# Two gate stripes torn between their token blocks, with the stick-breaking products half a chunk later in TensorE's order

**Profile.** The page is one execution under the profiler, slowest core; times in us unless marked ns, Lnnn a source line. Parts: engine busy times, 40 slices in busy tenths (PEclk is TensorE's granted clock), DMA queues, the critical chain, the costliest instruction groups (busy, mean ns, idle before and its releaser), DMA issues.

```text
span 1264.8 us, 14097 instructions
## 1 busy us (share of the span) xinstructions
PE 1211.1 (96%) x5905; PEld 595.1 (47%) x5905; DVE 295.5 (23%) x461; ACT 235.0 (19%) x316; POOL 225.6 (18%) x197
## 2 busy tenths in 40 slices
PE   8999999998999999999999997999999999999996
PEld 8987778887633333333333332333333333333332
DVE  3426263322421211121121112112211111121112
ACT  5473676344210000000000000000000010000001
POOL 6876758983000000000000000000000000000000
PEclk9999999999899999999999999999999999999999
DMA  8643436547799999999999999999999999999994
GB/s 309 201 141 126 166 101 212 196 160 303 289 387 389 427 428 429 425 430 428 425 428 428 427 428 426 428 427 428 428 427 428 427 427 428 428 427 427 428 427 201
DMA packets 53929, 452.01 MB, mean 357 GB/s; under 512 B 6604, under 2 KB 6696, under 8 KB 29128
## 3 DMA queue, kind: packets, MB, share of 16 engines
q1 hardware_dynamic: 53864, 451.06, 86.7%
HBM read 450.00 MB, written 1.05 MB: 357 GB/s over the span
## 4 chain that ended last, share of the span: by engine, by line
PE 67%; DMA 28%; DVE 2%; ACT 1%; issue 1%; POOL 0%; DVEq 0%; SPq 0%; ACTq 0%; POOLq 0%
PE ps L1068 23%; DMA ring<-in_w_down 14%; PE ps L693 11%; PE ps L1086 11%; DMA ring<-in_w_gu 11%; PE ps L678 7%; PE ps L1039 3%; PE ps L1009 3%; PE ps L990 3%; DMA kv_small<-in_w_down 3%; PE ps L1102 1%; PE ps L714 0%; PE ps L801 0%; PE ps L859 0%; DMA h<-in_x 0%
## 5 line engine op out<-in xcount | busy, mean ns | idle before, releaser
L433 POOL TENSOR_TENSOR w_parts<-ring,w_parts 128x512 fp32r<-128x512 f32 x162 | 215.8, 1371 | 63.9 <-ACT w_parts L1221 59.8
L1086 PE MATMUL ps<-ring,xbuf 128*64 128x512 f32 x752 | 170.1, 597 | 9.1 <-DMA ring<-in_w_down 9.1
L1068 PE MATMUL ps<-ring,nT 128*64 128x512 f32 x768 | 170.7, 595 | 6.9 <-DMA ring<-in_w_gu 6.9
L582 POOL TENSOR_SCALAR ss<-ss 128x2 f32<-128x2 f32 (+2 forms) x7 | 1.4, 193 | 969.3 <-ACT junk L1211 965.8
L1068 PE MATMUL ps<-ring,xs 128*64 128x512 f32 x768 | 171.5, 595 | 1.3 <-DMA ring<-in_w_gu 1.3
L1884 DVE TENSOR_SCALAR xbuf<-ps 128x512 f32<-128x512 f32 x32 | 22.1, 692 | 535.8 <-PE ps L1068 535.8
L693 PE MATMUL ps<-w_parts,xT_hi 128*128 128x512 f32 x352 | 112.0, 399 | 0.0
L1068 PEld LDWEIGHTS ps<-ring,nT 128*64 128x64 f32 x768 | 53.2, 137 | 114.4 <-issue 97.0
L1086 PEld LDWEIGHTS ps<-ring,xbuf 128*64 128x64 f32 x752 | 51.2, 137 | 115.3 <-issue 96.7
L1068 PEld LDWEIGHTS ps<-ring,xs 128*64 128x64 f32 x768 | 55.3, 137 | 105.5 <-issue 102.1
L1451 ACT ACTIVATE xbuf<-xbuf 128x512 f32<-128x512 f32 x32 | 20.2, 630 | 451.2 <-DVE xbuf L1884 451.2
(11 more groups left out here) (269 smaller groups left out, 1125.4 us busy)
## 6 DMA issues: line engine op xcount, KB each, us to landing
ring<-in_w_gu SPq DMA_DIRECT2D x96, 2048.0 KB, 31.1
ring<-in_w_down SPq DMA_DIRECT2D x46, 2048.0 KB, 33.0
kv_small<-in_w_gu SPq DMA_DIRECT2D x17, 2048.0 KB, 30.3
gates_xn<-in_w_gu SPq DMA_DIRECT2D x15, 2048.0 KB, 29.7
ring<-in_w_in SPq DMA_DIRECT2D x24, 1024.0 KB, 5.4
gates_xn<-in_w_down SPq DMA_DIRECT2D x9, 2048.0 KB, 34.6
kv_small<-in_w_down SPq DMA_DIRECT2D x7, 2048.0 KB, 35.2
ring<-in_w_ssd_out SPq DMA_DIRECT2D x4, 1024.0 KB, 5.1
```

Source lines behind the costliest of these rows:

```text
L433: ops.tensor_tensor(w_lo[:, m % SPLIT, c], ring_slot(m)[:, c], w_hi[:, m % SPLIT, c], ALU.subtract).then_inc(lo_ready[name], 1)
L1068: i = mm(ps[64 * half:64 * half + 64, 4 + q, :], xg[:, k, (j % GE) * SLOTS:(j % GE + 1) * SLOTS], w[:, q * FF + half * 512:q * FF + half * ...
L1086: i = mm(ps[64 * half:64 * half + 64, 6, :], actT[:, c, fh * 64:fh * 64 + 64], w[:, k % 4, half * 512:(half + 1) * 512], start=(k == 0), s ...
```

**Starting point.**

| what | us or share |
|---|---|
| median of three runs | 1266.23 us |
| the profiled execution, its time | 1266.91 us |
| the profiled execution, its span | 1264.8 us |
| TensorE busy | 1211.1 us, 96% |
| VectorE, ScalarE, GpSimd busy | 295.5, 235.0, 225.6 us |
| granted TensorE clock, whole span | 0.99 |
| chain that ended last: TensorE, DMA | 67%, 28% |
| DMA over the span | 357 GB/s |

**Computes.**

```python
proj = n @ w_in[i]
gates = jax.nn.sigmoid(proj[..., SPLIT_V:])          # 256 x 2048
...
logits = jnp.einsum('bhtd,bhsd->bhts', q_blk, kt).astype(jnp.float32) * scale
mask = key_pos[None, :] < q_pos[:, None]
log_beta = jax.nn.log_sigmoid(logits)
log_stay = jnp.where(mask, jax.nn.log_sigmoid(-logits), 0.0)
rev = lax.cumsum(log_stay, axis=3, reverse=True)      # the triangular products
after = jnp.concatenate([rev[..., 1:], jnp.zeros_like(rev[..., :1])], axis=-1)
w = jnp.where(mask, jnp.exp(log_beta + after), 0.0)
return jnp.einsum('bhts,bhsd->bthd', w.astype(vt.dtype), vt)   # the value products
```

**Change tried.** Each of four gate chunks is cut between its two token blocks, and `sb_stay` and `sb_values` are put into the cut: `sb_stay` comes half a chunk later and `sb_values` half a chunk later in the list of instructions. No instruction is added to or taken from the arithmetic. `chunk_used` is still raised after a chunk's second block only.

```diff
-            def stripe(n, src, parts=(0, 1), tr=None, tiles=None):
+            def stripe(n, src, parts=(0, 1), tr=None, tiles=None, blocks=range(TB)):
...
-                if n >= 2 and parts[0] == 0:
+                if n >= 2 and parts[0] == 0 and blocks[0] == 0:
...
-                        token_products(n, src, c, b0, tiles)
+                        token_products(n, src, c, b0, tiles, blocks)
...
-                i.then_inc(chunk_used if b == TB - 1 else xo_half, 1)
+                if b == TB - 1:
+                    i.then_inc(chunk_used, 1)
+                elif n == FIRST["xo"] + 1:
+                    i.then_inc(xo_half, 1)
...
+            first, second = range(1), range(1, TB)
             sb_logits(0)
             sb_logits(1)
             stripe(FIRST["gate"] + 1, xT, parts=(0,))
+            stripe(FIRST["gate"] + 1, xT, parts=(1,), blocks=first)
             sb_stay(0)
             sb_stay(1)
-            stripe(FIRST["gate"] + 1, xT, parts=(1,))
+            stripe(FIRST["gate"] + 1, xT, parts=(1,), blocks=second)
+            stripe(FIRST["gate"] + 2, xT, parts=(0,), blocks=first)
             sb_values(0)
             sb_values(1)
-            stripe(FIRST["gate"] + 2, xT, parts=(0,))
+            stripe(FIRST["gate"] + 2, xT, parts=(0,), blocks=second)
             sb_logits(2)
             sb_logits(3)
             stripe(FIRST["gate"] + 2, xT, parts=(1,))
+            stripe(FIRST["gate"] + 3, xT, parts=(0,), blocks=first)
             sb_stay(2)
             sb_stay(3)
-            stripe(FIRST["gate"] + 3, xT, parts=(0,))
+            stripe(FIRST["gate"] + 3, xT, parts=(0,), blocks=second)
+            stripe(FIRST["gate"] + 3, xT, parts=(1,), blocks=first)
             sb_values(2)
             sb_values(3)
             pe.wait_ge(normed, NORMED[TR_Y])
             pe.wait_ge(sb_min, 4)
             pair_transposes(xs, (0, 1))
-            stripe(FIRST["gate"] + 3, xT, parts=(1,))
+            stripe(FIRST["gate"] + 3, xT, parts=(1,), blocks=second)
             pe.wait_ge(sb_out, 4)
             pair_transposes(xs, (2, 3))
```

**Outcome.** The kernel needs nearly the same time, 0.42% less.

The kernel after took 1263.14 us, the median of ten runs (1261.68 to 1264.58); the kernel before, in ten runs beside it, 1268.78 us (1265.56 to 1271.88). The ratio is 0.9958, with a 95% interval of 0.9945 to 0.9971: between 3.7 and 7.0 us of 1268.78 us. The two profiled executions differ by 4.3 us (span 1264.8 us before, 1260.5 us after), and the trace can follow those microsecond by microsecond.

The account below looks back on a forecast made before the run. TensorE was taken to set the pace from 139 to 200 us, standing only for VectorE's masks; the experts are bound by DMA. Gains of 2.8 and 1.8 us sum to 4.6 us, giving 1261.6 us, range 1260.2 to 1264.4 us.

Parts of the forecast that it names:

- First pair: First two heads' `sb_stay` calls: half chunk fills the 2.86 us wait, TensorE stands 1.7 us at second mask; 2.8 us gained.
- The values: `sb_values` of the first pair: mask ready at 165.23 us, TensorE comes at 165.8 us, so no new wait.
- The clock: After the first wait: granted clock 0.52 for 3.4 us, 1.6 us of lost work; with the half chunk it stays up.
- The feared loss: At the first pair's second mask: the 1.7 us stand pulls the clock down again, 1.6 us more, giving 1263.2 us.
- Second pair: Second two heads: logits come 2.8 us earlier, ScalarE and VectorE follow, half chunk covers the whole 1.80 us wait.
- The way to the end: From the front to the end: gain reaches the experts, their DMA-bound stream moves forward whole, 4.6 us come off.
- the feared pace: After 190 us: GpSimd's low parts, following ScalarE's squares, give the 4.6 us back as a wait; about 1266 us.

**Why the prediction was right, and where one step was not.**

The forecast was 1261.6 us, from 1266.23, with a range of 1260.2 to 1264.4 us; the time was 1263.14 us. A half chunk is one token block's 12 matmuls, 2.8 us; a pair is two calls of `sb_stay`. The main cause of the gain is useful work put into TensorE's waits for VectorE's masks. From the first product of the second gate stripe to the first of the output projection the kernel took 53.93 us before and 49.33 us after, 4.60 us less, and 4.6 us was the forecast sum. With discarded matmuls in the first wait instead of useful ones, the same stretch took 53.92 us: keeping TensorE busy there is worth nothing, moving work is worth the whole.

- First pair, right. The half chunk fills the first wait, and the pair's end is set by the second mask, made at the same time as before. The forecast stand there of 1.7 us was 1.61 us, and the gates went on at 160.19 us (160.3 forecast, 160.26 before) with half a chunk less to do.
- The values, right. TensorE reaches them at 165.83 us with no wait. With the triangular products alone moved, a wait of 1.16 us stood there and the stretch gained 3.40 us: the move of the values protects 1.2 us.
- The clock, half right. It stayed up as forecast (1.00 against 0.52 from 155.0 to 158.4 us). The prediction counted 1.6 us of lost work at half clock among 6.3 us that were lost, and took it back by stopping the first pair's gain at 2.8 us. As a loss of its own it was worth nothing: the run with discarded matmuls kept the clock at full speed and gained 0.01 us, as the second mask set the end either way. The feared loss, that the new stand of 1.7 us pulls the clock down again and the kernel takes 1263.2 us, did not come: behind that stand, from 158.4 to 162.0 us, the clock was 1.00. That the time lies at 1263.14 us is a coincidence.
- Second pair, the step that failed: "the logits come 2.8 us earlier, ScalarE and VectorE follow", so that a wait of 1.80 us stays to be covered. VectorE followed by only 1.9 us. It has four normalising operations in its queue ahead of the second softplus, which run into GpSimd's low part and now take 1.4 to 1.5 us each (0.49, 0.49, 1.52 and 1.40 us before). With only the first pair's chunks cut, the wait at the second pair grew to 2.65 us and the stretch kept 1.87 us. So the terms are 1.9 us for the first pair and 2.7 us for the second, not 2.8 and 1.8. Their sum came out as forecast by luck: the half chunk (2.8 us) was just long enough to cover 2.65 us as well, which the prediction had not worked out.
- The way to the end, right. From the projection to the first expert the time is 134.22 us before and 134.65 after, so 0.4 us is given back, by the gather ahead of the first expert, which runs more at half clock (5.82 us at a granted clock of 0.63, against 5.34 us at 0.69). From the first expert to the end it is 930.40 and 930.35 us: the DMA stream moved forward whole, as far as single traces show it, for over all six kernels traced this length lies between 929.82 and 931.69 us. GpSimd's low parts, the feared pace, ended no wait of TensorE between 140 and 345 us.

The ten-run medians differ by 5.6 us and the traces by 4.3; the interval of 3.7 to 7.0 us holds both, and nothing in the traces explains more than 4.3. The kernel before is the more uneven one: 31 further runs of it lie between 1265.35 and 1272.13 us, with a median of 1266.79 us, 3.65 us above the kernel after. What its longer runs lose, no trace here shows. The forecast was 1.5 us too low. Of these, 0.27 us are gain that did not reach the end of the trace; the rest is spread between runs: the forecast started from a median 0.68 us below the profiled run before (1266.91 us), and the median after is 0.56 us above its profiled run (1262.58 us).

**What to carry to other kernels.**

A wait of an in-order engine is worth what useful work can be moved into it, up to the next release that the move does not make earlier; look one release further before adding up waits. Two waits in one chain are not separate terms: what is won at the first arrives at the second only if the engine that releases it has nothing else queued ahead. Work at a low clock that ended before a later release cost nothing here (53.93 us with the fall of the clock, 53.92 without).

**What the runs showed of the hardware.**

VectorE and GpSimd slow each other. The mask operation of 128x256 took 1.31 and 1.38 us beside GpSimd's low part and 0.42 us when that was held back; four tiles of the low part took 7.39 us there, with VectorE's product of 128x2048 beside the last of them, and 5.05 us elsewhere (GpSimd's timeline before):

```profile
155.47 7.39 POOL L433 TENSOR_TENSOR w_parts<-ring,w_parts 128x512 fp32r<-128x512 f32 x4 [3.58 <-ACT w_parts L1221]
168.13 5.05 POOL L433 TENSOR_TENSOR w_parts<-ring,w_parts 128x512 fp32r<-128x512 f32 x4 [5.27 <-ACT w_parts L1221]
```

The two slowed masks began at 155.70 and 157.05 us, each while a tile was under way (from 155.47 and 156.69 us), and each ended 0.28 us behind the end of that tile (156.73 and 158.15 us). The Trainium skill, SBUF — State Buffer, section "Who interferes with whom", states that a VectorE instruction with two SBUF inputs contends with a GpSimd instruction that reads SBUF, and that the ports they share are an exclusive lock. The trace agrees with the first (1.31 against 0.42 us), and the masks that end just behind a tile are what the second would give.

The clock can fall in the router's stretch at a cost that differs between kernels, and this moves the end by as much as a small change does: from the projection to the first expert, 135.60 us in one order of the gates and 134.22 us in the order of before. In the windows of the kernel with only the first pair's chunks cut, the clock (third column from the end) is low from 322 us on, while the first expert's bias is multiplied (8 matmuls of 512 columns, no wait, 4.00 us busy); these 8 matmuls took 3.39 us, and 2.02 us before:

```profile
318.00:322.00 4.00, 4.00 (x36) 3.92 (x35) 1.88 (x7) 3.06 (x5) 0.89 (x2) 1.00 1.04 446
322.00:326.00 4.00, 4.00 (x13) 1.31 (x13) 2.38 (x12) 3.38 (x7) 0.00 (x0) 0.55 0.99 422
```

There was no wait of TensorE ahead of it: it had been multiplying 32 columns at a time in the router. Before, the same window had a clock of 0.94 and the fall came later:

```profile
322.00:326.00 4.00, 3.84 (x25) 2.18 (x23) 3.36 (x15) 3.67 (x4) 0.30 (x1) 0.94 1.01 430
326.00:330.00 4.00, 3.28 (x12) 3.04 (x13) 2.28 (x10) 1.13 (x5) 0.00 (x0) 0.50 0.99 422
```

In the front, the clock fell (0.52, close to the lower of its two levels of 1.2 and 2.4 GHz) after the wait of 2.86 us before the change. It stayed at 1.00 over the products that followed the wait of 1.61 us with the whole change (first fence) and the wait of 2.65 us with only the first pair's chunks cut (second fence):

```profile
158.40:162.00 3.60, 3.59 (x20) 3.19 (x21) 3.50 (x2) 1.35 (x2) 3.60 (x2) 1.00 0.02 5
```

```profile
180.40:183.90 3.50, 3.41 (x22) 3.21 (x23) 2.71 (x5) 2.37 (x3) 0.00 (x0) 1.00 0.72 275
```

The Trainium skill, TensorE: Matmul & The Clock Gate, section "What's actually happening", states that the gate follows how busy TensorE has been; the fall after the wait of 2.86 us agrees. Why none followed the wait of 2.65 us, and why the fall comes earlier in one router than in another, no run here shows.
